# Hybrid S5 and pooling block on eight cores: low lambda powers shared by all pairs, y summed on TensorE, first u tile ahead of v

**Profile.** The page is one execution under the profiler, slowest core; times in us unless marked ns, Lnnn a source line. Parts: engine busy times, 40 slices in busy tenths (PEclk is TensorE's granted clock), DMA queues, the critical chain, the costliest instruction groups (busy, mean ns, idle before and its releaser), DMA issues.

```text
span 639.1 us, 8289 instructions; the slowest of 8 cores (629.7 to 639.1 us)
## 1 busy us (share of the span) xinstructions
PE 481.6 (75%) x3178; PEld 292.2 (46%) x3178; DVE 192.1 (30%) x453; ACT 91.9 (14%) x154; POOL 3.9 (1%) x8
## 2 busy tenths in 40 slices
PE   7799897999989729999966665666666766666664
PEld 3666676788854513565433242433324232333311
DVE  3876867589888861200000000000000000000001
ACT  3832354211130111200000000000000000000011
POOL 0000000000000000000000000000000000000000
PEclk9799798897988858999999999999999999999998
DMA  8989955055587999999999999999999999999991
GB/s 256 331 266 285 332 176 194 0 198 198 198 298 278 320 347 345 332 336 348 339 340 339 340 341 345 342 339 333 342 343 340 347 336 345 332 346 347 337 358 70
DMA packets 26646, 190.80 MB, mean 299 GB/s; under 512 B 2976, under 2 KB 2976, under 8 KB 3744
## 3 DMA queue, kind: packets, MB, share of 16 engines
q1 hardware_dynamic: 26608, 190.28, 87.1%
HBM read 189.74 MB, written 0.52 MB: 298 GB/s over the span
## 4 chain that ended last, share of the span: by engine, by line
PE 32%; DMA 30%; SPq 27%; DVE 5%; issue 3%; ACT 2%; DVEq 0%; ACTq 0%
DMA raw<-weights 28%; SPq L452 26%; PE ps L1269 11%; PE ps L1424 4%; PE ps L1425 4%; PE ps L1426 4%; PE ps L1344 3%; DMA xs<-xT 2%; PE ps L1292 2%; PE ps L1359 2%; PE ps L1315 1%; PE ps L1323 1%; ACT U L541 1%; DVE lam L770 1%; DVE lam L745 1%
## 5 line engine op out<-in xcount | busy, mean ns | idle before, releaser
L1269 PE MATMUL ps<-raw,H 128*64 128x256 f32 x1408 | 166.7, 382 | 72.6 <-DMA raw<-weights 72.6
L1269 PEld LDWEIGHTS ps<-raw,H 128*64 128x64 f32 x1408 | 108.2, 137 | 134.0 <-issue 104.0
L1269 PE MATMUL ps<-raw,F 128*64 128x512 f32 x352 | 84.7, 600 | 41.0 <-DMA raw<-weights 41.0
L1169 DVE SCALAR_TENSOR_TENSOR fr<-ps,fin,sl 128x256 f32<-128x256 f32 x11 | 5.3, 484 | 338.3 <-PE ps L1269 338.3
L1269 PEld LDWEIGHTS ps<-raw,F 128*64 128x64 f32 x352 | 25.1, 136 | 89.5 <-issue 89.2
L1424 PE MATMUL ps<-w_hi,H_hi 128*128 128x512 f32 x128 | 54.2, 423 | 0.0
L1425 PE MATMUL ps<-w_lo,H_hi 128*128 128x512 f32 x128 | 51.6, 403 | 0.0
L1426 PE MATMUL ps<-w_hi,H_lo 128*128 128x512 f32 x128 | 51.2, 400 | 0.0
L641 ACT COPY F<-ps 128x256 f32<-128x256 f32 x11 | 4.1, 372 | 176.8 <-PE ps L1277 176.8
L1424 PEld LDWEIGHTS ps<-w_hi,H_hi 128*128 128x128 f32 x128 | 25.3, 197 | 8.2 <-issue 2.7
L634 ACT ACTIVATE sl<-ps,fin 128x256 f32<-128x256 f32 x11 | 5.2, 473 | 163.4 <-PE ps L1269 163.4
(11 more groups left out here) (164 smaller groups left out, 367.3 us busy)
## 6 DMA issues: line engine op xcount, KB each, us to landing
raw<-weights SPq DMA_DIRECT2D x169, 1024.0 KB, 32.4
xs<-xT SPq DMA_DIRECT2D x4, 1024.0 KB, 14.6
raw<-x_rows SPq DMA_DIRECT2D x4, 1024.0 KB, 10.9
bb<-blocks SPq DMA_DIRECT2D x1, 1536.0 KB, 10.9
near<-x_near SPq DMA_DIRECT2D x1, 640.0 KB, 6.3
c_in<-c_in SPq DMA_DIRECT2D x1, 512.0 KB, 13.0
res_row<-x_own SPq DMA_DIRECT2D x1, 512.0 KB, 11.5
gfin<-norm_final SPq DMA_DIRECT2D x2, 256.0 KB, 12.7
```

Of the source, the lines that this page charges most:

```text
L1269: ins = mm(ps[OWN * h:OWN * h + OWN, bank, at_:at_ + n], stationary, moving[:, n * h:n * h + n], start=first, stop=last)
```

**Old kernel.**

| quantity | value |
| --- | --- |
| time, median of 3 | 641.5 us (640.47 to 642.52) |
| profiled execution | 640.7 us, span of its slowest core 639.1 us |
| spans of the eight cores | 629.7 to 639.1 us |
| TensorE / VectorE / ScalarE busy | 481.6 / 192.1 / 91.9 us |
| data moved | 190.80 MB, mean 299 GB/s |

**Task.**

```python
h = rms_norm(x)                                   # x: (1, 512, 2048) float32
u, v = split(h @ w_in)                            # 1024 + 1024 columns
lam_bar = exp(lam * step)                         # 64 groups x 64 complex states
bu = einsum(u by group of 16, ((lam_bar - 1) / lam) * b)
states = scan: s[t] = lam_bar * s[t-1] + bu[t]
y = real(einsum(states, c)) + d_skip * u
g = gelu(y)
y_ssm = g * sigmoid(g @ w_glu + b_glu)
y_pool = (trailing means over 2/4/8/16 of v, minus v) @ w_pool + b_pool, scaled
x = x + concat([y_ssm, y_pool]) @ w_out
x = x + (silu(rms_norm(x) @ w_gate) * (rms_norm(x) @ w_up)) @ w_down   # d_ff = 5632
return rms_norm(x)
```

**Change tried.** The first eight powers of lambda are doubled once for all 32 pairs (`lam_low_powers`), and each round's table begins with a copy of them instead of three doubling steps. The rotated states are no longer combined on VectorE: cos and sin products stay in two tensors, and TensorE sums four products and the skip term, which ScalarE multiplies, in PSUM; gelu reads PSUM. The products of v begin after the first u tile; the pooled x is made in four parts; the first u tile and the first x block are loaded in two pieces. The order of the stream, of the buffers and of all three engines is new, and there are 8 warm-up products instead of 12. `lam_scaled` and its semaphores are defined and never used. The table of buffers is left out here.

```diff
-    t = [("u", 0, 0), ("rows", 3, 0), ("u", 0, 1), ("v", 0, 0), ("v", 0, 1), ("v", 0, 2), ("v", 0, 3), ("v", 1, 0),
-         ("rows", 2, 0), ("v", 1, 1), ("v", 1, 2), ("u", 0, 2), ("v", 1, 3), ("rows", 1, 0), ("pool", 0, 0),
-         ("u", 0, 3), ("rows", 0, 0), ("u", 1, 0), ("u", 1, 1), ("u", 1, 2), ("u", 1, 3), ("out", 8, 0),
-         ("glu", 0, 0), ("out", 9, 0), ("out", 10, 0), ("glu", 1, 0), ("out", 0, 0), ("out", 11, 0), ("out", 12, 0),
-         ("out", 1, 0), ("out", 13, 0), ("out", 14, 0), ("out", 15, 0), ("out", 2, 0), ("glu", 0, 1), ("out", 3, 0),
-         ("glu", 1, 1), ("out", 4, 0), ("out", 5, 0), ("out", 6, 0), ("out", 7, 0)]
+    t = [("u", 0, 0), ("u", 0, 1), ("u", 0, 2), ("rows", 2, 0), ("v", 0, 0), ("v", 0, 1), ("v", 0, 2), ("v", 0, 3),
+         ("rows", 3, 0), ("v", 1, 0), ("v", 1, 1), ("v", 1, 2), ("v", 1, 3), ("rows", 0, 0), ("u", 0, 3),
+         ("rows", 1, 0), ("out", 0, 0), ("pool", 0, 0), ("out", 8, 0), ("u", 1, 0), ("u", 1, 1), ("u", 1, 2),
+         ("out", 1, 0), ("u", 1, 3), ("out", 2, 0), ("glu", 0, 0), ("out", 3, 0), ("out", 4, 0), ("out", 9, 0),
+         ("out", 10, 0), ("out", 11, 0), ("out", 12, 0), ("glu", 1, 0), ("out", 13, 0), ("out", 5, 0), ("out", 6, 0),
+         ("out", 14, 0), ("glu", 0, 1), ("out", 15, 0), ("out", 7, 0), ("glu", 1, 1)]
...
 PE_FIRST = [("u", 0, 0), ("u", 0, 1), ("u", 0, 2), ("u", 0, 3), ("u", 1, 0), ("u", 1, 1), ("u", 1, 2), ("u", 1, 3),
-            ("out", 8, 0), ("out", 9, 0), ("out", 10, 0), ("out", 11, 0), ("out", 12, 0), ("out", 13, 0),
-            ("out", 14, 0), ("out", 15, 0), ("glu", 0, 0), ("glu", 1, 0), ("glu", 0, 1), ("glu", 1, 1),
+            ("out", 8, 0), ("out", 9, 0), ("out", 10, 0), ("out", 11, 0), ("glu", 0, 0), ("out", 12, 0),
+            ("glu", 1, 0), ("out", 13, 0), ("out", 14, 0), ("out", 15, 0), ("glu", 0, 1), ("glu", 1, 1),
             ("out", 0, 0), ("out", 1, 0), ("out", 2, 0), ("out", 3, 0), ("out", 4, 0), ("out", 5, 0), ("out", 6, 0),
             ("out", 7, 0)]
 PE_ORDER = [AT[t] for t in PE_FIRST] + list(range(41, TILES))
...
-ROW_ORDER = [3, 2, 1, 0]
+ROW_ORDER = [2, 3, 0, 1]
...
+    RT = at("RT", [P, 2, RK, OWN], f32, R_HA)
+    lam_base = at("lam_base", [P, 2, PAIRS, 8], f32, keep_at["res_row"])
+    base_tmp = at("base_tmp", [P, 2, PAIRS, 4], f32, R_HA + 2 * KB)
...
         place(AT["u", 0, 0], -1, ("xp", 0))
-        place(AT["u", 0, 0], 3, ("v", 0))
-        place(AT["u", 0, 0], 7, ("v", 1))
-        place(AT["u", 0, 0], 11, ("v", 2))
-        place(AT["u", 0, 0], 11, ("v", 3))
-        place(AT["u", 0, 0], 15, ("v", 4))
-        place(AT["u", 0, 1], 3, ("v", 5))
-        place(AT["u", 0, 1], 7, ("v", 6))
-        place(AT["u", 0, 1], 7, ("v", 7))
-        place(AT["u", 0, 2], 7, ("PLt", 0))
-        place(AT["u", 0, 2], 7, ("lamTr", 0))
-        place(AT["u", 0, 2], 11, ("pool", 0))
-        place(AT["u", 0, 2], 11, ("lamTi", 0))
+        place(AT["u", 0, 0], -1, ("xp", 1))
+        place(AT["u", 0, 0], -1, ("xp", 2))
+        place(AT["u", 0, 0], -1, ("xp", 3))
+        place(AT["u", 0, 0], 15, ("v", 0))
+        place(AT["u", 0, 0], 15, ("v", 1))
+        place(AT["u", 0, 1], 3, ("v", 2))
+        place(AT["u", 0, 1], 7, ("v", 3))
+        place(AT["u", 0, 1], 7, ("v", 4))
+        place(AT["u", 0, 1], 15, ("v", 5))
+        place(AT["u", 0, 1], 15, ("v", 6))
+        place(AT["u", 0, 1], 15, ("v", 7))
+        place(AT["u", 0, 2], 15, ("PLt", 0))
+        place(AT["u", 0, 2], 15, ("lamTr", 0))
+        place(AT["u", 0, 2], 15, ("lamTi", 0))
+        place(AT["u", 0, 2], 15, ("pool", 0))
+        place(AT["u", 0, 3], 15, ("lamTr", 1))
         place(AT["u", 0, 3], 15, ("jpool", 0))
-        place(AT["u", 0, 3], 15, ("lamTr", 1))
-        place(AT["u", 0, 3], 15, ("Z", 0))
-        place(AT["u", 0, 3], 15, ("lamTi", 1))
-        place(AT["u", 1, 0], 3, ("ut", 0))
-        place_bu(0, (AT["u", 1, 0], 7), (AT["u", 1, 0], 8), (AT["u", 1, 0], 9), (AT["u", 1, 0], 10))
-        place_bu(1, *((AT["u", 1, 1], 15),) * 4)
-        place(AT["u", 1, 1], 15, ("Z", 1))
-        place(AT["u", 1, 3], 3, ("C", 0))
-        place(AT["u", 1, 3], 15, ("lamTr", 2))
-        place(AT["u", 1, 3], 15, ("C", 1))
-        place(AT["u", 1, 3], 15, ("lamTi", 2))
-        place(AT["out", 8, 0], 3, ("ut", 1))
-        place(AT["out", 8, 0], 3, ("Z", 2))
-        place_bu(2, *((AT["out", 9, 0], 3),) * 4)
-        place(AT["out", 13, 0], 3, ("lamTr", 3))
-        place(AT["out", 15, 0], 3, ("lamTi", 3))
-        place_bu(3, *((AT["glu", 0, 0], 3),) * 4)
-        place(AT["glu", 1, 0], 3, ("Z", 3))
-        place(AT["glu", 1, 0], 3, ("C", 2))
-        place(AT["glu", 1, 0], 3, ("C", 3))
+        place(AT["u", 1, 0], 3, ("Z", 0))
+        place(AT["u", 1, 0], 7, ("lamTi", 1))
+        place(AT["u", 1, 0], 15, ("ut", 0))
+        place_bu(0, *((AT["u", 1, 0], 15),) * 4)
+        place_bu(1, (AT["u", 1, 1], 11), (AT["u", 1, 1], 12), (AT["u", 1, 1], 13), (AT["u", 1, 1], 14))
+        place(AT["u", 1, 2], 11, ("Z", 1))
+        place(AT["u", 1, 2], 11, ("lamTr", 2))
+        place(AT["u", 1, 2], 15, ("lamTi", 2))
+        place(AT["u", 1, 3], 15, ("C", 0))
+        place(AT["u", 1, 3], 15, ("ut", 1))
+        place(AT["out", 9, 0], 3, ("C", 1))
+        place_bu(2, *((AT["out", 10, 0], 3),) * 4)
+        place(AT["out", 12, 0], 3, ("Z", 2))
+        place(AT["out", 12, 0], 3, ("lamTr", 3))
+        place(AT["glu", 1, 0], 3, ("lamTi", 3))
+        place_bu(3, *((AT["out", 15, 0], 3),) * 4)
+        place(AT["out", 15, 0], 3, ("C", 2))
+        place(AT["out", 15, 0], 3, ("Z", 3))
+        place(AT["out", 15, 0], 3, ("C", 3))
...
+            sp.dma_start(raw[RAW_SLOT[AT["u", 0, 0]]][:, 0:2 * NW], weights[0, :, 0:2 * NW]).then_inc(u_first, 16)
             sp.dma_start(near[:, :], x_near).then_inc(xn_full, 16)
-            load(0)
-            load_x(0)
+            sp.dma_start(xs[:, 0:2, :], xT[0, :, 0:2]).then_inc(x_first, 16)
+            sp.dma_start(raw[RAW_SLOT[0]][:, 2 * NW:], weights[0, :, 2 * NW:]).then_inc(raw_full[RAW_SLOT[0]], 16)
+            sp.dma_start(xs[:, 2:4, :], xT[0, :, 2:4]).then_inc(x_full[0], 16)
+            for n in range(1, 3):
+                load(n)
             load_x(1)
-            for n in range(1, 5):
-                load(n)
             load_x(2)
-            for n in range(5, 13):
+            for n in range(3, 8):
                 load(n)
             sp.dma_start(c_in[:, :, :, :], c_raw_in).then_inc(c_full, 16)
-            load(13)
-            load_x(3)
-            for n in range(14, 20):
+            for n in range(8, 11):
                 load(n)
             sp.wait_ge(near_sq, 1)
             sp.dma_start(bb[:, :], blocks).then_inc(bb_full, 16)
-            for n in range(20, 41):
+            for n in range(11, 15):
+                load(n)
+            load_x(3)
+            for n in range(15, 41):
                 load(n)
             wait_tile(sp, AT["out", 15, 0])
+            sp.wait_ge(lam_rdy, ROUNDS)
             sp.dma_start(res_row[:, :, :], x_own).then_inc(xo_full, 16)
...
                 elif kind == "gelu":
-                    wait_emptied(act, ("C", r))
-                    nc.scalar.activation(g_f[:, 2 * r:2 * r + 2, :], y_sb[:, :, :], ACT.Gelu).then_inc(g_rdy, 1)
+                    wait_aux(act, ("C", r))
+                    nc.scalar.activation(g_f[:, 2 * r:2 * r + 2, :],
+                                         ps[:, 4, 0:2 * OWN].rearrange("p (n t) -> p n t", n=2), ACT.Gelu).then_inc(freeB, 1)
+                elif kind == "du":
+                    wait_emptied(act, ("ut", r))
+                    for n in range(4 * r, 4 * r + 4):
+                        last = nc.scalar.activation(du[:, n, :], u_ownT[:, n, :], ACT.Copy,
+                                                    scale=cs[:, C_DSKIP + n:C_DSKIP + n + 1])
+                    last.then_inc(du_rdy, 1)
...
-        def lam_start(eng, step):
-            step(eng.memset(lam[:, 0, :, P - 1:P], 1.0))
-            step(eng.memset(lam[:, 1, :, P - 1:P], 0.0))
+        def lam_low_powers(eng, step, settle):
+
+            step(eng.memset(lam_base[:, 0, :, 7:8], 1.0))
+            step(eng.memset(lam_base[:, 1, :, 7:8], 0.0))
+            settle()
+            for i in range(3):
+                n = 2 ** i
+                src, dst, t = slice(8 - n, 8), lam_base[:, :, :, 8 - 2 * n:8 - n], base_tmp[:, :, :, 0:n]
+                both = [P, 2, PAIRS, n]
+                step(eng.tensor_tensor(dst, lam_base[:, :, :, src],
+                                       lp[:, i, 0, :].unsqueeze(1).unsqueeze(3).to_broadcast(both), mult))
+                step(eng.tensor_tensor(t, lam_base[:, ::-1, :, src], lps[:, i, :, :].unsqueeze(3).to_broadcast(both), mult))
+                settle()
+                step(eng.tensor_tensor(dst, dst, t, add))
+                settle()
         def lam_parts(i):
         def lam_products(eng, step, tmp, r, i, ks):
             n = 2 ** i
```

(192 more changed lines are left out.)

21 lines of the change are left out of this document (8 added, 13 removed).

**Forecast.** Transfers were taken to bind late, DMA near full from about 208 us, so only earlier DMA idle time could move the end. Gains of 5 us for u and 2 us for earlier states gave 641.5 - 7 = 634.5 us, range 627 to 642.

**Outcome.** The kernel now needs 1.2% more time.

The changed kernel took 650.45 us (median), the kernel before 642.01 us beside it. The ratio is 1.0117 with a 95% interval of 1.007 to 1.0163, so it is slower. The prediction was 634.5 us, with 627 to 642 as its range.

The account below looks back on a forecast made before the run.

Parts of the forecast that it names:

- What binds: Late in the kernel transfers bind, DMA near full from about 208 us; only DMA idle time before that can move the end.
- Less VectorE work: Shorter lambda tables, combining, y sum and skip products save some 13 us of VectorE, mostly behind u, where it buys little.
- Two us at the middle of u: Ahead of the middle of u, TensorE waits 3.34 us for U rows behind table 1; about 2 us should go.
- One to two us from the start: Undivided u work in front, four fewer warm-up products and split first transfers may give 1 to 2 us.
- Added products at about 1 us a round: The 24 added small products cost about 1 us of TensorE a round, two rounds before or near u's end.
- States earlier by 13 us of work: With states earlier, some idle DMA between 176 and 208 us, about 6 us, is recovered; 2 us counted.
- The way to the other side: Round 1's late gelu blocks the first glu product and the queue stalls on its buffers: 646 us; slower 0.11.

**Why the prediction was wrong.**

The changed kernel ran at 1.0117 of the kernel before (1.007 to 1.0163), where a gain of 7 us had been forecast. The main cause of the loss is the new order of jobs, at two places, and not the new arithmetic. One place is Z of round 3, the products of the lambda table with U that the last state in front is made from: it stands behind the y products of round 2. The other is the end of the third u tile, where the pool tile and ScalarE's copy of the lambda table come late. With Z of round 3 put ahead of the round 2 products, the pool tile and the transposes at the third u tile put sooner, and 12 warm-up products, the changed kernel ran at 0.9981 (0.9941 to 1.0021), all of its arithmetic kept. With the 12 warm-up products alone it ran at 1.0198.

- *What binds.* The forecast was that transfers bind late, and that only DMA idle time before 208 us moves the end. Transfers do bind, but the second half of this step failed. The idle stretches that it named did fill, 112 to 128 us from 0 to 104 GB/s and 192 to 208 us from 276 to 332, others opened, and by 208 us both kernels had moved the same, 50.3 and 50.4 MB (medians). All of the loss arose after that: 210 GB/s from 240 to 256 us where it had been 348. By 304 us the changed kernel had moved 80.4 MB, not 82.9, and 2.5 MB at 340 GB/s are 7.4 us. A stretch where DMA is full has nothing to gain from an earlier chain and can still lose by a later one.
- *Less VectorE work.* Some 13 us were forecast; busy time fell by 10.3 us. That most of it buys nothing was right. The arithmetic alone, in the order of before, finished the out projection 3.0 us sooner and took 640.6 us beside 639.5, in a single comparable execution. DMA was full from 224 to 256 us, and the data moved by 304 us was the same, 82.7 MB beside 82.9.
- *Two us at the middle of u.* This step failed. The shorter table was to let the copies of U begin sooner, as TensorE had waited there. They no longer waited for the table but for TensorE's last product of that half, and began at 101.6 us instead of 98.8 (medians), for TensorE itself was late: at the end of the third u tile it waited 2.10 us for a copy that ScalarE did behind x blocks and squares, and 1.85 us for the pool tile, which now loads behind an out tile. The granted clock of the slowest core fell to 0.60 behind these waits. Putting the three jobs sooner held the clock at 1.00, let the copies begin at 97.0 us, ahead of the 98.8 of the kernel before, and brought the last u product to 165.3 us, from 171.3 with Z first and 169.8 without it. So the table was read rightly as a wait; what was left out is that TensorE would wait elsewhere first.
- *One to two us from the start.* This step failed too. After one and a half u tiles the changed kernel was 8.6 us ahead, but 5.9 us of this were three v tiles put behind that point, and the other 2.7 us were gone half a tile later. The last v tile landed 6.0 us later than before, at 68.8 us, since its buffer is freed by v products that now stand behind the whole first u tile, and since 1.5 MB of `blocks` are now loaded ahead of it. With 8 warm-up products the clock of the slowest core was 0.71 from 16 to 24 us and 0.50 to 32 us; with 12 it was 1.00, the last u product stayed at 169.8 us, and the time did not fall. In the kernel before, 8 instead of 12 cost 0.24% (0.04 to 0.43).
- *Added products at about 1 us a round.* Mis-sized, and the forecast had no row for it: the 40 products of round 3 took from 242.35 to 248.13 us, 5.8 us, where the 16 of before took 1.1. This was not the cause by itself. With y back on VectorE and nothing else the ratio was 1.012, as that of the change, and once Z of round 3 was first, the stretch from the last u product to the last residual sum was 86.4 us with y on TensorE and 86.3 with y on VectorE. The products cost time where Z stands behind them.
- *States earlier by 13 us of work.* The step that was left out. Z of round 3 stands behind the products of round 2 and their gelu, so VectorE waited 3.98 us for it where it had waited 1.17, and the last state in front came at 229.2 us instead of 222.0 (medians), 2.4 us of this because u ended later. The queue needs Z, that state and the last products to free its next buffers; it waited 28.4 us for them where it had waited 14.8. With Z first, the stretch from the last u product to the last residual sum shrank from 90.1 to 85.6 us with 8 warm-up products and to 86.4 with 12, y still on TensorE; in the kernel before it was 84.8.
- *The way to the other side.* The forecast named 646 us by a late gelu of round 1 that would block the first glu product. The direction was that of the result, the mechanism not: that gelu was done at 189.1 us and the product ran at 206.58 us with no wait. The stall came behind the gelu of round 2, at Z of round 3.

On the clock, the Trainium skill, in "TensorE: Matmul & The Clock Gate", section "HAM oscillation — how this bites in real kernels", tells of a kernel whose waits for data let the clock drop to half, so that each stretch of work starts slow. By that rule a wait costs more than its length, and the trace of the slowest core agrees: 3.95 us of waits, and behind them pool products of 3.71 us where they take 1.97 us at a granted clock of 1.00. On two of the eight cores the clock stayed at 1.00 all the same.

Left open: which of the three moves at the third u tile does most, how the loss divides between the two places in time (with 12 warm-up products and Z first a single execution took 644.49 us beside 639.54), what 8 warm-up products would cost in the mended order, and whether 0.9981 is a gain at all.

**What to carry to other kernels.**

Where a queue is full and an engine chain frees its buffers, work taken off the chain can buy nothing (3.0 us sooner at the last residual sum, and 640.6 us beside 639.5), while one job put ahead of the chain's next link can cost time at once: check who waits for the last link before a job with slack is placed in front of it. A head start counts only up to the next tile that the stream has to deliver, and products moved back free their buffers later. When progress is compared at one product, count what else each kernel has done by then. When jobs are gathered at one point, look at what each of them waits for there; here the clock fell behind such waits.

**What the runs showed of the hardware.**

The time of small products did not follow their number. In the kernel before, the products of round 2 are one row of 32 records in 0.69 us (TensorE's timeline):

```profile
223.38 0.69 PE L1368 MATMUL ps<-SS,cf 128*32 128x64 f32 x32 [3.36 <-DVE hA L1037]
```

The granted clock was 1.00 there. Those of round 3, in the same kernel, took 1.10 us at a clock of 0.50:

```profile
235.20 1.10 PE L1368 MATMUL ps<-SS,cf 128*32 128x64 f32 x32 [11.13 <-DVE y_sb L1098]
```

In the changed kernel those of round 2 are 80 records from 221.12 to 225.76 us, 4.6 us: 2.5 times the records, 6.7 times the time. Part of this is the clock, which was 0.50 up to 224.2 us and 1.00 behind it. At equal clock a record still took longer: some 65 ns against 34 at 0.50, and some 36 ns against 22 at 1.00. Before, two products follow one another in a group of 32 output partitions before the next group begins, now five do. The Trainium skill, "TensorEngine Tiling (Array Packing)", section "Key Properties", says that different tiles of the array can load weights and multiply in parallel, by which longer runs within one group would overlap less; no run here changed that order by itself, so the cause is not shown.
